# Turned activations moved 32 bytes on in their buffer, in every stage

### Which function is being tuned?

```python
def first_block(x, ...):
    h = x
    for i in range(DEPTH):
        mix = gla_mixer(h, ...) if i % N_MIXERS == 0 else mlstm_mixer(h, ...)
        h = layer_norm(ALPHA * h + mix, ln_g[i, 0], ln_b[i, 0])
        ffn = grouped_moe(h, router_w, moe_w1[i], moe_w3[i], moe_w2[i])
        h = layer_norm(ALPHA * h + ffn, ln_g[i, 1], ln_b[i, 1])
    return h

def second_block(x, c, ...):
    for l in range(DEPTH):
        h = rms(x, g_mix[l]) * (1.0 + sc1) + sh1
        parts = jnp.split(h @ w_in[l], IN_SPLITS, axis=-1)
        ...
        gate_a = jax.nn.sigmoid(parts[3 + 3 * N_B])
        gate_b = jax.nn.sigmoid(parts[4 + 3 * N_B])
        mixed = gate_a * y_a + gate_b * y_b
        x = x + gt1 * (mixed @ w_out[l])
        h2 = rms(x, g_mlp[l]) * (1.0 + sc2) + sh2
        x = x + gt2 * (jnp.square(jax.nn.relu(h2 @ w_ff1[l])) @ w_ff2[l])
    return x
```

### What was edited?

`TH` and `TL` now start 8 elements (32 bytes) after the start of `T2` in every stage, where they started at its first element. `TMH` and `TML`, which had that place already and served the two feed-forwards alone, are gone, and so is the function that chose between the pairs. `T2` keeps its size and place. `TF` and the 42 filler matmuls that read `T2[:, 2048:2304]` are as they were.

```diff
--- before.py
+++ after.py
@@ -672,17 +672,10 @@
 
         T2 = sb("T2", [128, 4104], F32R)
         TF = nc.alloc_sbuf_tensor_at("TF", [128, 4096], F32, offset=nc.sbuf_base - 4 * 4104)
-        TH = T2[:, 0:2048].rearrange("p (k i) -> p k i", k=8)
-        TL = T2[:, 2048:4096].rearrange("p (k i) -> p k i", k=8)
-
-        TMH = T2[:, 8:2056].rearrange("p (k i) -> p k i", k=8)
-        TML = T2[:, 2056:4104].rearrange("p (k i) -> p k i", k=8)
+        TH = T2[:, 8:2056].rearrange("p (k i) -> p k i", k=8)
+        TL = T2[:, 2056:4104].rearrange("p (k i) -> p k i", k=8)
         F = sb("F", [128, 8, 256])
         FR = nc.alloc_sbuf_tensor_at("FR", [128, 2048], F32R, offset=nc.sbuf_base - 4 * 2048)
-
-        def parts_of(kind, name):
-
-            return (TMH, TML) if kind == "rms" and name[1] == 2 else (TH, TL)
 
         def ar(o, *shape, dt=None):
             n = int(np.prod(shape))
@@ -1572,10 +1565,10 @@
                                 o = p[:, 256 * x:256 * x + 256]
                                 for k in (2 * g, 2 * g + 1):
                                     c = slice(128 * k, 128 * k + 128)
-                                    mm(o, h[:, c], TMH[:, k, :], k == 0 and x == xs[0], False)
+                                    mm(o, h[:, c], TH[:, k, :], k == 0 and x == xs[0], False)
                                     if i:
-                                        mm(o, h[:, c], TML[:, k, :], False, False)
-                                    ins = mm(o, lw[:, c], TMH[:, k, :], False, i > 0 and k == 7)
+                                        mm(o, h[:, c], TL[:, k, :], False, False)
+                                    ins = mm(o, lw[:, c], TH[:, k, :], False, i > 0 and k == 7)
                                 if i and g == 3:
                                     ins.then_inc(*to("unit", "used", u))
                             if i == 0:
@@ -1583,7 +1576,7 @@
                                 for x, u, (h, lw) in zip(xs, us, got):
                                     o = p[:, 256 * x:256 * x + 256]
                                     for k in (2 * g, 2 * g + 1):
-                                        ins = mm(o, h[:, 128 * k:128 * k + 128], TML[:, k, :], False, k == 7)
+                                        ins = mm(o, h[:, 128 * k:128 * k + 128], TL[:, k, :], False, k == 7)
                                     if g == 3:
                                         ins.then_inc(*to("unit", "used", u))
                         also(("ff_up", l, i), ("used", us[-1]))
@@ -1668,7 +1661,7 @@
                 two = slice(2 * g, 2 * g + 2)
                 w.wait_ge(*after(kind + "_col", *name, 2 * g))
                 w.wait_ge(*after(kind + "_col", *name, 2 * g + 1))
-                e.activation(parts_of(kind, name)[0][:, two, :], F[:, two, :], ACT.Copy).then_inc(*to("column", kind + "_hi", *name, g))
+                e.activation(TH[:, two, :], F[:, two, :], ACT.Copy).then_inc(*to("column", kind + "_hi", *name, g))
 
             rs, nb = tiny("ln_rs", 2), tiny("ln_nb", 2)
 
@@ -2174,7 +2167,7 @@
             def column_lo(kind, name, g):
                 two = slice(2 * g, 2 * g + 2)
                 w.wait_ge(*after(kind + "_hi", *name, g))
-                th, tl = parts_of(kind, name)
+                th, tl = TH, TL
                 tt(tl[:, two, :], F[:, two, :], th[:, two, :], SUB).then_inc(*to("v_split", kind + "_split", *name, g))
 
             mv, rs, nb = tiny("ln_mv", 4, 2), tiny("ln_rs", 2), tiny("ln_nb", 2)
```

### Where does the old version spend its time?

The page is one execution under the profiler, slowest core; times in us unless marked ns, Lnnn a source line. Parts: engine busy times, 40 slices in busy tenths (PEclk is TensorE's granted clock), DMA queues, the critical chain, the costliest instruction groups (busy, mean ns, idle before and its releaser), DMA issues.

```text
span 1494.5 us, 20626 instructions
## 1 busy us (share of the span) xinstructions
PE 1454.0 (97%) x8453; PEld 1067.1 (71%) x8453; DVE 905.2 (61%) x1541; ACT 627.4 (42%) x1006; POOL 37.1 (2%) x39
## 2 busy tenths in 40 slices
PE   7999999998999999999799999999999999999998
PEld 6885343335888644343478987999987898889997
DVE  4986111117877611111599987998879976775555
ACT  6453121114344321121455654544446566464443
POOL 0000000000000000000120000000002000000000
PEclk9999999999999999999999999999999999999999
DMA  9878999996464999999665564799965533445540
GB/s 374 314 319 348 425 426 427 426 426 266 183 230 193 387 427 426 427 426 426 273 218 193 192 230 169 281 374 357 346 226 183 184 127 115 167 170 182 186 168 29
DMA packets 59063, 420.19 MB, mean 281 GB/s; under 512 B 6657, under 2 KB 6721, under 8 KB 8658
## 3 DMA queue, kind: packets, MB, share of 16 engines
q1 hardware_dynamic: 58322, 417.17, 70.8%
q0 software_dynamic: 640, 1.61, 0.4%
HBM read 417.71 MB, written 1.05 MB: 280 GB/s over the span
## 4 chain that ended last, share of the span: by engine, by line
PE 85%; DVE 10%; ACT 3%; issue 1%; DMA 0%; SPq 0%; DVEq 0%; ACTq 0%
PE ps L867 82%; DVE lo L2100 2%; DVE AR L2093 2%; PE ps L1511 1%; PE ps L1246 1%; DVE AR L2090 1%; ACT AR L1999 1%; PE ps L1482 1%; DVE TINY L2093 0%; DVE ACC L2093 0%; DMA F<-in_xT 0%; PE ps L983 0%; ACT T L1671 0%; DVE AR L2728 0%; PE ps L993 0%
## 5 line engine op out<-in xcount | busy, mean ns | idle before, releaser
L2100 DVE TENSOR_TENSOR lo<-raw,hi 128x1024 fp32r<-128x1024 f32 x300 | 363.5, 1236 | 96.2 <-ACT hi L1653 95.5
L1653 ACT ACTIVATE hi<-raw 128x1024 fp32r<-128x1024 f32 x300 | 310.5, 1057 | 186.3 <-PE ps L867 179.7
L867 PE MATMUL ps<-T,hi 128*128 128x256 f32 x1792 | 325.1, 284 | 8.6 <-ACT hi L1653 7.5
L867 PEld LDWEIGHTS ps<-T,hi 128*128 128x128 f32 x1792 | 278.4, 190 | 16.9 <-ACT hi L1653 7.5
L867 PE MATMUL ps<-hi,T 128*128 128x512 f32 x896 | 286.1, 394 | 1.4 <-ACT T L1671 1.1
L867 PE MATMUL ps<-T,lo 128*128 128x256 f32 x896 | 249.1, 280 | 0.0
L867 PEld LDWEIGHTS ps<-hi,T 128*128 128x128 f32 x896 | 168.3, 188 | 38.0 <-ACT T L1671 1.5
L867 PE MATMUL ps<-lo,T 128*128 128x512 f32 x448 | 174.5, 390 | 0.0
L867 PEld LDWEIGHTS ps<-T,lo 128*128 128x128 f32 x896 | 169.2, 189 | 0.0
L867 PE MATMUL ps<-hi,AF 128*128 128x512 f32 x512 | 163.3, 390 | 0.0
L2093 DVE SCALAR_TENSOR_TENSOR AR<-AR,ps 128x512 f32<-128x512 f32 x52 | 35.4, 685 | 170.6 <-ACT AR L1829 108.0
(11 more groups left out here) (249 smaller groups left out, 1755.6 us busy)
## 6 DMA issues: line engine op xcount, KB each, us to landing
raw<-in_moe SPq DMA_DIRECT2D x76, 1024.0 KB, 13.8
raw<-in_b_ff SPq DMA_DIRECT2D x64, 1024.0 KB, 4.9
AR<-in_moe SPq DMA_DIRECT2D x60, 1024.0 KB, 13.1
raw<-in_ada SPq DMA_DIRECT2D x48, 1024.0 KB, 6.8
ring<-in_moe SPq DMA_DIRECT2D x44, 1024.0 KB, 13.1
raw<-in_b_in SPq DMA_DIRECT2D x24, 1024.0 KB, 6.5
raw<-in_b_gate SPq DMA_DIRECT2D x16, 1024.0 KB, 4.7
ACC<-in_moe SPq DMA_DIRECT2D x12, 1024.0 KB, 15.2
```

What stands on the lines that cost most here:

```text
L867: return e.matmul(o, l, r, start=a, stop=z, skip_group_check=True)
L1653: e.activation(hi[n % NC][:, :], raw[place[c]][:, 1024 * half:1024 * half + 1024], ACT.Copy).then_inc(*to("hi", "hi", n))
L2100: tt(lo[n % NC][:, :], r, hi[n % NC][:, :], SUB).then_inc(*to("lo", "lo", n))
```

### How long did it take before?

| | |
|---|---|
| median of 3 runs | 1497.28 us (1497.05 to 1497.3) |
| span of the profiled execution | 1494.5 us |
| TensorE busy | 1454.0 us, 97% |
| VectorE busy | 905.2 us, 61% |
| ScalarE busy | 627.4 us, 42% |
| chain that ended last | PE 85%, of it the products of line 867 82%; DVE 10%; ACT 3% |
| DMA | 420.19 MB, mean 281 GB/s |

### What was predicted before the run?

TensorE was taken to set the end (82% of the chain of waits, busy 97% of the span). Gates' 2.6 us plus about 0.9 from q/k products, 3.5 us off 1497.28, gave 1493.8 us, range 1490.5 to 1496.8.

### Did it help?

About level: a run takes 0.23% more time than it did.

| | before | after |
|---|---|---|
| median | 1497.28 us (1495.78 to 1498.0, 7 runs) | 1500.58 us (1499.41 to 1504.22, 7 runs) |
| ratio, 95% interval | | 1.0023 (1.0014 to 1.0033) |
| span of the profiled execution | 1494.5 us | 1498.1 us |

The account below looks back on a forecast made before the run.

Parts of the forecast that it names:

- I count 0: Products where T stands and 512 columns of hi or lo stream: moving T was taken to change their time by 0.
- The gain: Gate and first-half q/k products streaming 256 columns of T: 384 triples, 10 ns faster each, 3.8 us, 3.5 at the end.
- The discount for the expert stages: q/k products ahead of expert stages that also keep the DMA engines full: only about 0.9 of their 1.3 us counted.
- The rival named: Standing T, read 32 bytes off, costs 1344 matmuls 5 ns each, 6.7 us; about 1500.5 us; slower had chance 0.08.

### Why was the prediction wrong?

The kernel became 0.23% slower (ratio 1.0023, 1.0014 to 1.0033), 1500.58 us against 1497.28, where 1493.8 us and a gain were forecast.

- **The step that failed: "I count 0" for the products in which the moved activations are the standing operand.** It rested on the length of their weight loads, 188 ns, and on there being no row of such a product with moved activations. After the change the loads still take 188 ns, but three matmuls of 512 streamed columns take 0.6996 us where they took 0.6824. There are 448 such triples: 17.2 ns x 448 = 7.7 us. That is the main cause of the loss; with the gain below it leaves 4.4 us of TensorE's time, of which 3.6 us reached the end of the span. It was shown by putting the standing operand of 128 of them (the output products) back to a multiple of 512 bytes from the weights, which is zero distance in what follows: those fell to 680 ns a triple in the attention layers, the other long products stayed at 700, and the kernel came to 1.0003 of the time before (0.9994 to 1.0012).

- **The gain was there, at about the forecast size.** Products that stream 256 columns of the activations went from 0.3593 to 0.3507 us a triple; 384 x 8.6 ns = 3.3 us, where 10 ns a triple, 3.8 us, were forecast, and 3.5 us of it at the end. The pace of one stage carried over to another, since it was the same kind of product.

- **The discount for the expert stages had the right direction; its size was not tested.** It was guessed that stages with full DMA engines would swallow part of what comes ahead of them, 0.4 us of the 1.3 us of gain there. The first layer's long products ended later by 0.9 us (119.4 against 118.5 us), and after the expert stage the next product with standing activations began 0.5 us later (356.6 against 356.1). So part of the delay passed through; what the gain alone would have done was not run.

- **The rival named was the right one, with the wrong reason.** "The standing operand, read 32 bytes off, costs 5 ns a matmul" gave 1500.5 us; measured were 5.7 ns (17.2 / 3). The 5 ns came from no row, and that the time agrees to 0.1 us is luck (a slower kernel had a chance of 0.08): the loss was larger than that sum has it, and not all of it reached the end. Nor is it the place of the standing operand that costs. With the split weights moved by the same 32 bytes as well, the activations stood where the change puts them, and the long products were back at 680 ns and the short ones at 360. With the weights moved alone and the activations of those products unmoved, the long ones took 700 and the short ones 355. A long product outside the change, with another standing operand, went from 680 to 700 in both. So the distance between the standing and the streamed operand counts. In the long products its sign does not; in the short ones it does, with 359 ns at zero, 351 where the streamed operand starts 32 bytes on, and 355 where it starts 32 bytes before.

- **Why the same distance helps one product and hurts the other.** With the 512-column matmuls cut into halves of 256 on the same moved standing activations, a half took 118.3 ns, not the 126 that the long products' loss of 5.7 ns on the unmoved 120 would give. Other products that stream 256 columns from 32 bytes before the standing operand take the same 118.3 ns (354.8 a triple): attention products that the change leaves alone, and the gates with the weights moved alone. In the former the activations that were moved play no part, and in the latter they stream instead of standing. So the length of the stream decides, together with the sign of the distance, and not which operand was moved. The halves at zero distance were not measured.

What stays open is what in the memory or in TensorE makes the distance count, and what else does: with the activations 64 bytes on, most of the gate's triples took 353 or 354 ns and those of three weight units 340, at one and the same distance. The Trainium skill's page "TensorE: Matmul & The Clock Gate" says, in the section "Architectural detail: the array is 16× 32×32, not 1× 128×128", that TensorE's queue can bring a weight load forward beside matmuls still in flight. The trace agrees that loads and matmuls overlap (1067.1 us of loads beside 1454.0 us of matmuls in a span of 1494.5 us). Reads of a standing operand then fall together with reads of a streamed one, which would fit, but no run here separates the two reads. The Trainium skill's page "SBUF — State Buffer", section "Operand start alignment", lets a float32 operand start at any multiple of 4 bytes, and says that this is about legality and not speed; these runs fit that, since the kernels ran with every place tried, all of them multiples of 32 bytes, and the long products' pace differed by 2.5% (0.6824 against 0.6996 us).

### What carries over to other kernels?

When a change moves a buffer, go through every role that it has in a matmul, and where a role has no measured row with the new place, give it a price both ways instead of zero; here one role gained 8.6 ns a triple and the other lost 17.2. Read the pace from the starts of successive matmuls: the listed duration of the weight load stayed at 188 ns while the products slowed. A placement that is good for short streams should be given to the products with short streams alone, by views of their own, and the low part must keep the wanted distance too. No run here did that for all the long products: with 128 of 448 triples put back the loss was gone, and a gain over the kernel before was not shown.

### What was not expected of the hardware?

In this kernel the pace of float32r matmuls that follow each other without a gap changed with the relative start of the two operands. At a distance that is a multiple of 512 bytes they took 227 ns for 512 columns and 120 ns for 256. For 512 columns it was 233 ns at 32 bytes either way and at 64 bytes. For 256 columns it was 117 ns with the streamed operand 32 bytes on, 118.3 ns with it 32 bytes before, and 117 to 118 ns on average by stage with it 64 bytes on. A standing low part put 8704 bytes after its high part, 17 times 512, ran as fast as one put 8192 bytes after it (680 ns a triple). With only the low part off, by 64 bytes, a triple took 693 ns, between the 680 of none off and the 700 of both off by 32; a price of 6.7 ns for that one matmul alone would give 687, so the three do not simply add up.
